# Behind five additions, GpSimd makes a weight chunk's low half and block 1's normalisation is reordered

## The diff under test

In all five stages GpSimd makes the second chunk's low part, in two halves, once the first chunk's low part and the second chunk's high part are there. VectorE makes block 0's low halves before block 1's sum, and takes a part of block 1's squares as it did for block 0's. At the end of `add_ahead` VectorE waits for the chunk's low part. `shared_guess` gives ScalarE 640 of the 1024 columns, `shared_square` gives VectorE the other 384; the special case of the window attention stage (`doubled`) is gone.

```diff
@@ GpSimd
+                if s == ("norm", "ahead") and net[net_at(at) - 1][0] == "add":
+                    m = at.chunk - 1 + AHEAD
+                    pool.wait_ge(lo_split, m)
+                    pool.wait_ge(hi_split, m + 1)
+                    for k, done in enumerate((front_half_lo, lo_split)):
+                        cols = slice(k * 1024, (k + 1) * 1024)
+                        nc.gpsimd.tensor_tensor(w_lo[:, m % RING, cols], raw[:, m % RAW, cols], w_hi[:, m % RING, cols].bitcast(f32),
+                                                ALU.subtract).then_inc(done, 1)
@@ ScalarE, add_ahead
-                x_guess(1, then)
+                shared_guess(1, then)
@@ VectorE
-            def add_ahead(factor, at, then, doubled):
+            def add_ahead(factor, at, then):
 
                 add(factor, at, [0])
                 shared_square(0, then)
                 shared_mean(0, then)
                 norm_scale("at", then, [0], 0, 2)
+                norm_lo("at", then, C, [0])
                 add(factor, at, [1])
-                norm_lo("at", then, C, [0])
-                if doubled:
-                    lo_part(then.chunk - 1 + AHEAD, 0)
-                    norm_scale("at", then, [1], 0, 2)
-                    norm_lo("at", then, C, [1])
-                    lo_part(then.chunk - 1 + AHEAD, 1).then_inc(lo_split, 1)
-                    return
-                lo_part(then.chunk - 1 + AHEAD, 0).then_inc(front_half_lo, 1)
+                shared_square(1, then)
+                shared_mean(1, then)
                 norm_scale("at", then, [1], 0, 2)
-                lo_part(then.chunk - 1 + AHEAD, 1).then_inc(lo_split, 1)
                 norm_lo("at", then, C, [1])
+                dve.wait_ge(lo_split, then.chunk + AHEAD)
```

More of the change, by code:

```diff
@@ L473, in halves_before @@
         def halves_before(at):
-            return sum(net[i] == ("norm", "ahead") and net[i - 1][0] == "add" and net[i + 1][0] != "swa"
-                       and before[i][1].chunk < at.chunk for i in range(len(net) - 1))
+            return sum(net[i] == ("norm", "ahead") and net[i - 1][0] == "add" and before[i][1].chunk < at.chunk
+                       for i in range(len(net) - 1))
         SEEN_BLOCKS = ((0, P), (P, SEEN))
@@ L674, in scale, with net_at @@
                 last.then_inc(probs_scaled, 2)
+            def net_at(at):
+                return [then for _, then in before].index(at)
             for s, at in before:
@@ L2190, in _ @@
                     else:
-                        add_ahead(last[1], last_at, at, net[i + 1][0] == "swa")
+                        add_ahead(last[1], last_at, at)
                 elif s[0] in ("post", "add") and net[i + 1][0] == "norm":
```

## The computation

```python
def rms_norm(x, g):
    xf = x.astype(jnp.float32)
    y = xf * lax.rsqrt(jnp.mean(xf * xf, axis=-1, keepdims=True) + RMS_EPS)
    return (y * g.astype(jnp.float32)).astype(x.dtype)
...
    for layer in range(DEPTH):
        h = h + FFN_RES_SCALE * swiglu(rms_norm(h, ffn1_norm[layer]), ffn1_w_in[layer], ffn1_w_out[layer])
        hn = rms_norm(h, mix_norm[layer])
        if layer < N_A_LAYERS:
            qkv = (hn @ sb_w_qkv[layer]).reshape(B, S, 3, SB_HEADS, HEAD_DIM)
            o = stick_breaking_attention(qkv[:, :, 0], qkv[:, :, 1], qkv[:, :, 2])
            h = h + o.reshape(B, S, SB_HEADS * HEAD_DIM) @ sb_w_o[layer]
        else:
            ...
            h = h + o.reshape(B, S, SWA_Q_HEADS * HEAD_DIM) @ swa_w_o[j]
        h = h + FFN_RES_SCALE * swiglu(rms_norm(h, ffn2_norm[layer]), ffn2_w_in[layer], ffn2_w_out[layer])
        if layer == N_A_LAYERS - 1:
            kv = (rms_norm(h, kv_norm) @ kv_w).reshape(B, S, 2, SWA_KV_HEADS, HEAD_DIM)
```

## Where the time went without the edit

| | us |
|---|---|
| time, median of 3 runs | 1762.26 (1762.1 to 1762.57) |
| the profiled execution's own time | 1762.52 |
| its span | 1760.7 |
| TensorE matmuls busy | 1743.5 (99%) |
| VectorE busy | 1209.1 (69%) |
| ScalarE busy | 859.8 (49%) |
| GpSimd busy | 72.1 (4%) |

### Profiler output for the unedited kernel

One profiled execution on the slowest core, in us unless ns is written; L12 is line 12 of the kernel. 1 busy time (PEld: TensorE's weight loads), 2 busy tenths in 40 slices (PEclk: granted clock), 3 DMA queues, 4 the chain that ended last, 5 costly groups with the idle time before them and its releaser, 6 DMA issues. The chain is left out here.

```text
span 1760.7 us, 24343 instructions
## 1 busy us (share of the span) xinstructions
PE 1743.5 (99%) x9629; PEld 1494.7 (85%) x9629; DVE 1209.1 (69%) x1280; ACT 859.8 (49%) x1063; POOL 72.1 (4%) x119
## 2 busy tenths in 40 slices
PE   9999999999999999999999999999999999999998
PEld 7988888888888888888888888888888888878887
DVE  7775575557566576667777766766676667877665
ACT  7545465556555464446343466533453434654343
POOL 1000000000120000000000000000010000410000
PEclk9999999999999999999999999999999999999999
DMA  9536355555646355555655553556556555355552
GB/s 309 196 101 211 121 190 192 191 191 187 198 161 214 123 186 193 191 191 180 207 175 191 196 168 131 169 192 203 178 179 226 186 191 191 109 168 191 200 181 96
DMA packets 216032, 319.17 MB, mean 181 GB/s; under 512 B 5841, under 2 KB 175969, under 8 KB 215954
## 3 DMA queue, kind: packets, MB, share of 16 engines
q1 hardware_dynamic: 210754, 301.23, 50.5%
q0 software_dynamic: 5056, 16.59, 3.0%
q10 hardware_dynamic: 144, 0.26, 0.0%
HBM read 315.70 MB, written 1.05 MB: 180 GB/s over the span
## 5 line engine op out<-in xcount | busy, mean ns | idle before, releaser
L1430 DVE TENSOR_TENSOR w_lo<-raw,w_hi 128x2048 fp32r<-128x2048 f32 x275 | 628.7, 2289 | 257.3 <-ACT w_hi L794 256.9
L794 ACT ACTIVATE w_hi<-raw 128x2048 fp32r<-128x2048 f32 x282 | 537.9, 1910 | 249.7 <-PE Y L2456 159.7
L2290 PE MATMUL C<-at_hl,w_hi 128*128 128x512 f32 x1424 | 339.0, 390 | 0.0
L2290 PEld LDWEIGHTS C<-at_hl,w_hi 128*128 128x128 f32 x1424 | 265.1, 188 | 53.6
L2456 PE MATMUL Y<-w_hi,hid_h 128*128 128x512 f32 x692 | 215.7, 393 | 0.7 <-DVE hid_l L1775 0.4
L2456 PE MATMUL Y<-w_lo,hid_h 128*128 128x512 f32 x692 | 213.9, 390 | 0.0
L2456 PE MATMUL Y<-w_hi,hid_l 128*128 128x512 f32 x692 | 213.4, 390 | 0.0
L2294 PEld LDWEIGHTS C<-at_hl,w_lo 128*128 128x128 f32 x1424 | 183.0, 191 | 7.2
L2294 PE MATMUL C<-at_hl,w_lo 128*128 128x256 f32 x1424 | 185.2, 283 | 0.0
L2456 PEld LDWEIGHTS Y<-w_lo,hid_h 128*128 128x128 f32 x692 | 129.9, 188 | 28.0
L2456 PEld LDWEIGHTS Y<-w_hi,hid_l 128*128 128x128 f32 x692 | 129.9, 188 | 27.8
(11 more groups left out here) (405 smaller groups left out, 2256.7 us busy)
## 6 DMA issues: line engine op xcount, KB each, us to landing
raw<-in_ffn_w_in SPq DMA_DIRECT2D x88, 1024.0 KB, 5.0
raw<-in_w_ff SPq DMA_DIRECT2D x64, 1024.0 KB, 5.4
raw<-in_ffn_w_out SPq DMA_DIRECT2D x44, 1024.0 KB, 5.0
raw<-in_w_mem_kv SPq DMA_DIRECT2D x16, 1024.0 KB, 5.4
raw<-in_w_qkv SPq DMA_DIRECT2D x12, 1024.0 KB, 5.2
raw<-in_sb_w_qkv SPq DMA_DIRECT2D x12, 1024.0 KB, 5.1
raw<-in_w_in_ab SPq DMA_DIRECT2D x8, 1024.0 KB, 10.7
raw<-in_w_mem_q SPq DMA_DIRECT2D x8, 1024.0 KB, 4.9
```

What stands on the lines that cost most here:

```text
L794: nc.scalar.activation(w_hi[:, n % RING, :], raw[:, n % RAW, :], ACT.Copy).then_inc(hi_split, 1)
L1430: V.tensor_tensor(w_lo[:, n % RING, :], raw[:, n % RAW, :], w_hi[:, n % RING, :].bitcast(f32), ALU.subtract).then_inc(lo_split, 1)
L2290: mm(tiles(C[:, 2 * pair + i, :], 2), wh[:, k, i * P:(i + 1) * P], hl[:, k, :, :], start=k == 0, stop=False)
```

## Forecast, written ahead of the run

The prediction took TensorE, busy for 99% of the span, to bound the kernel. Its terms, 0.65 + 1.4 + 1.3 - 0.85 - 0.85 = 1.65 us slower, gave 1763.9 us, range 1761.6 to 1766.0.

## Timing with the edit

New time over old: 1.0051, so slower.

The changed kernel took 1771.12 us (median of 6, 1770.16 to 1772.52) against 1762.41 us for the kernel before on the same chip: a ratio of 1.0051, with a 95% interval of 1.004 to 1.0061. It is 8.7 us slower, where 1.65 us were forecast.

What follows compares the result with a forecast made beforehand.

Steps and rivals of the forecast that it cites:

- the use of block 0's figure for block 1: Attention stage: block 0's 4.0 us from sum to transposes, applied to block 1, puts block 1's transposes at 1001.3, not 1000.82.
- putting block 0's low halves ahead of block 1's sum: Block 1's sum starts later; transposes' second half loses 0.65, 1.4 and 1.3 us in attention, key and query stages.
- gain 0.85 us in each gated stage: Two gated stages: sum moves by only 0.55 us, low-half waits of 0.52 and 0.48 us go; 0.85 us gained in each.
- GpSimd's speed: GpSimd's subtraction: 2.1 us for 128x1024, both halves some 4.3 us after ScalarE's high part, before TensorE wants them.
- worse risk: If GpSimd took 5 us for 128x1024, the lows would come late in each stage: some 1770 us.
- queued loads: Part of the worse risk: GpSimd also issues the gain and table loads, in order behind the new work; no separate size.

## Afterwards

### Why the prediction was wrong

**The main cause is a wait of VectorE for GpSimd that the prediction did not have.** In each of the five stages VectorE's part of block 1's squares, an instruction with two inputs in the on-chip memory (SBUF), stood still until GpSimd's reading subtraction ended: it took 1.90 to 2.00 us, on average 1.94, instead of 0.56 us, and always ended 0.42 us behind GpSimd. Its share is 5 x 1.38 = 6.9 us of the 8.7 us lost. With GpSimd filling the same memory with zeros for as long, and reading nothing, the instruction took 0.56 us and the kernel 1763.83 us instead of 1771.12. With GpSimd's subtraction kept and those squares given back to ScalarE, the kernel took 1764.69 us. The Trainium skill (SBUF — State Buffer, Who interferes with whom) states this: a VectorE instruction with two SBUF inputs contends with a GpSimd instruction that reads SBUF, not with one that only writes it. The same page of the Trainium skill (Summary: rules for kernel authors) adds that the one that is issued second is blocked until the first has finished. The traces agree in each part: the 0.42 us behind GpSimd's end, the 0.56 us beside fills, and, with the subtraction cut into eight pieces, 0.66 to 0.74 us between pieces and a time of 1768.61 us.

**The step that failed** is the use of block 0's figure for block 1. The prediction took the 4.0 us that block 0 needed from its sum to its transposes and moved it behind block 1's later sum. Block 0 ran through its squares before GpSimd had begun (992.07 against 995.43 in the changed kernel); block 1's fall into the middle of GpSimd's work. In the attention stage block 1's sum began 6.61 us behind block 0's, as forecast (6.6 us), but from this sum to the transposes it took 1002.77 - 997.43 = 5.34 us instead of 4.0; with GpSimd only filling it took 4.01 us (1001.19 - 997.18). The prediction treated GpSimd as an engine that costs nothing as long as it is done in time, and asked only how long it would take.

**The price was to be seen in the kernel before,** in both directions. VectorE's addition of two tiles in the on-chip memory in the window attention (line 2037) takes 0.69 us in four of its five uses; one took 1.13 us, beside two products of GpSimd. Two timelines of the kernel before, VectorE's and GpSimd's:

```profile
1517.93 0.69 DVE L2037 TENSOR_TENSOR arena<-arena 128x512 f32<-128x512 f32 x1
...
1528.99 1.13 DVE L2037 TENSOR_TENSOR arena<-arena 128x512 f32<-128x512 f32 x1
```

```profile
1528.97 2.06 POOL L673 TENSOR_TENSOR arena<-arena 128x256 f32<-128x256 f32 x2
```

And GpSimd waited for VectorE: its small copies in the same attention take 0.19 us as a rule; one took 0.71 us, and it ended at 1517.35, just behind a subtraction of VectorE with two on-chip inputs (to 1517.30). Two timelines of the kernel before, VectorE's and GpSimd's:

```profile
1515.01 2.29 DVE L1430 TENSOR_TENSOR w_lo<-raw,w_hi 128x2048 fp32r<-128x2048 f32 x1
```

```profile
1516.64 0.71 POOL L719 COPY arena<-arena 128x4 f32<-128x4 f32 x1 [1.51 <-ACT arena L1208]
```

**What the prediction had right** is the rest of the sum. It said that putting block 0's low halves ahead of block 1's sum would cost 0.65, 1.4 and 1.3 us in the attention, key and query stages and gain 0.85 us in each gated stage, 1.65 us in all. With the blocking taken away by GpSimd's fills, the stages moved by +0.62, +1.34, +1.25, -0.99 and -0.6 us and the time by 1.45 us, which is at the edge of the noise (interval of the ratio 0.9999 to 1.0018). So the reordering by itself is most likely a small loss: in three stages block 1's sum leaves later, TensorE waits for block 1's scaled tokens, and what the two gated stages gain does not make up for it.

**GpSimd's speed** was put at 2.1 us for 1024 columns and was 2.39 us. TensorE never waited for the low part it made, so this cost nothing by the path that the prediction had in mind; but GpSimd's end sets how long VectorE is blocked, and by an estimate from these durations (4.74 us for both halves instead of 4.2) some 0.5 us of each stage's 1.38 us come from it. The prediction's worse risk, some 1770 us if GpSimd took 5 us and the low parts came late, is near the measured time by chance: no low part came late. Its queued loads, part of that risk, came later but cost little: with block 1's squares given back to ScalarE VectorE waited 0.88 us for a gain's load in the key stage, with GpSimd only filling 2.20 us, and the stage was as long in both (+1.34 us).

**What is left** of the 8.7 us: 6.9 us of blocking and 1.45 us of order make 8.35 us. The six runs lie on both sides of that: three with a mean granted clock of 0.999 took 1770.2 to 1770.5 us, some 8 us more than before, and three with 0.998 took 1771.7 to 1772.5 us, 9.3 to 10.1 us more. The difference between the two fits a dip of TensorE's clock, told below, which was seen in the one profiled run (1771.70 us) but not tested by itself.

### What to carry to other kernels

Before work is given to an idle GpSimd, list what VectorE will do in that stretch: in these runs the squares and the tiny products on a single column (0.66 us instead of 0.16), which have both inputs in the on-chip memory, waited for the end of GpSimd's reading instruction, and a cast and a copy of GpSimd waited for VectorE's subtraction. VectorE's instructions that read one operand from TensorE's accumulators ran beside GpSimd's reading at their usual length (1.22 us for the sum), and the squares took their usual 0.56 us beside GpSimd's fills. A duration taken from one place of a kernel holds in another only if the same engines are running beside it; an instruction's largest duration in the trace of before tells sooner than its mean.

### What was not expected of the hardware

The blocking works in both directions. A cast of 128x128 on GpSimd took 0.29 us before; in the changed kernel it fell beside a two-input subtraction of VectorE that ended at 1009.03, and took 2.23 us, to 1009.18. The two timelines of the changed kernel, GpSimd's and VectorE's:

```profile
1006.95 2.23 POOL L781 CAST ident_b<-ident 128x128 bf16<-128x128 f32 x1
```

```profile
1006.63 2.40 DVE L1442 TENSOR_TENSOR w_lo<-raw,w_hi 128x2048 fp32r<-128x2048 f32 x1 [1.18 <-ACT w_hi L806]
```

TensorE's granted clock fell once in the five stages of the changed kernel's profile, in the key stage, behind a wait of 2.34 us for block 1's scaled tokens. A window of the changed kernel (stretch and its length, busy us of TensorE, its weight loads, VectorE, ScalarE and GpSimd with counts, granted clock, DMA share, GB/s):

```profile
1306.00:1309.00 3.00, 1.81 (x9) 1.81 (x10) 1.76 (x5) 0.60 (x1) 1.75 (x4) 0.69 0.78 235
```

The timeline's row of the transposes in that stretch:

```profile
1307.19 1.97 PE L2540 MATMUL C<-ident,xn 128*128 128x128 f32 x8 [2.34 <-DVE xn L1509]
```

A mean of 0.69 is a stretch partly at 1.2 GHz and partly at 2.4 GHz. The eight transposes there took 1.97 us, against 1.32 us in the attention stage. The stage took 3.65 us longer than in the kernel before; 1.34 us of that are the order (measured with GpSimd only filling) and 1.36 us the blocking (1.92 - 0.56), which leaves 0.95 us, by this estimate, for the dip. A wait of 2.60 us in the query stage left the clock at full speed (1.00 in 1509 to 1512).
